# Separate PSUM banks for two Hyena chains, a later transpose, early merge gates and later filter sums

**Profile.** One profiled execution on the slowest core, in us unless ns is written; L12 is line 12 of the kernel. 1 busy time (PEld: TensorE's weight loads), 2 busy tenths in 40 slices (PEclk: granted clock), 3 DMA queues, 4 the chain that ended last, 5 costly groups with the idle time before them and its releaser, 6 DMA issues.

```text
span 3114.0 us, 42078 instructions; the slowest of 8 cores (3075.8 to 3114.0 us)
## 1 busy us (share of the span) xinstructions
PE 2734.2 (88%) x14666; PEld 1437.1 (46%) x14904; DVE 1400.9 (45%) x2854; ACT 982.1 (32%) x1989; POOL 297.2 (10%) x408
## 2 busy tenths in 40 slices
PE   5787699998677777599999988999999999999898
PEld 2444344444344444345555443555555555544343
DVE  4556646566556565522222255555555555400102
ACT  3444445555222212111111133444444444300101
POOL 2223200000112222100000000000000000000000
PEclk9877799999888888799999999999999999999999
DMA  9773256564633334043333642333333333576977
GB/s 191 148 142 101 74 101 105 94 124 82 130 75 65 65 77 97 14 82 61 62 61 75 147 147 98 55 68 55 68 55 68 55 68 55 114 128 114 198 143 211
DMA packets 58638, 301.50 MB, mean 97 GB/s; under 512 B 5995, under 2 KB 17803, under 8 KB 27836
## 3 DMA queue, kind: packets, MB, share of 16 engines
q0 software_dynamic: 31536, 208.88, 38.7%
q1 hardware_dynamic: 26892, 89.91, 8.8%
HBM read 470.88 MB, written 36.75 MB: 163 GB/s over the span
## 4 chain that ended last, share of the span: by engine, by line
PE 73%; DVE 12%; DMA 5%; issue 5%; ACT 4%; POOL 1%; DVEq 0%; ACTq 0%; SPq 0%; POOLq 0%
PE pb L1642 24%; PE pb L1722 10%; PE pb L1523 9%; PE pb L1050 8%; PE pb L1324 5%; PE pb L1531 4%; PE pb L819 2%; PE pb L1416 2%; PE pb L1569 2%; DMA xg0x<-xmd 2%; DVE ocv0x L1285 2%; PE pb L880 1%; PE pb L1450 1%; PE pb L757 1%; DMA kscr<-Kst 1%
## 5 line engine op out<-in xcount | busy, mean ns | idle before, releaser
L1642 PE MATMUL pb<-h,ring 128*128 128x512 bf16 (+1 forms) x4141 | 762.2, 344 | 19.0 <-DVE h L805 8.9
L1642 PEld LDWEIGHTS pb<-h,ring 128*128 128x128 bf16 x4224 | 414.8, 98 | 365.4 <-issue 17.4
L1050 PE MATMUL pb<-ring,hT 128*128 128x512 bf16 x1241 | 289.6, 386 | 16.7 <-ACT Gn L1071 12.8
L1523 PE MATMUL pb<-hT,ring 128*128 128x512 bf16 (+1 forms) x1504 | 282.3, 344 | 1.7
L1324 PE MATMUL pb<-hT,ring 128*128 128x512 bf16 (+1 forms) x1128 | 241.8, 371 | 10.4 <-DVE modT L768 5.7
L1722 PE MATMUL pb<-ring,actB 128*128 128x512 bf16 x979 | 223.5, 382 | 5.9 <-DMA ring<-wdn 4.8
L1523 PEld LDWEIGHTS pb<-hT,ring 128*128 128x128 bf16 x1536 | 150.6, 98 | 128.2 <-issue 2.5
L1050 PEld LDWEIGHTS pb<-ring,hT 128*128 128x128 bf16 x1280 | 123.7, 99 | 154.3 <-issue 26.1
L1324 PEld LDWEIGHTS pb<-hT,ring 128*128 128x128 bf16 x1152 | 119.5, 105 | 118.0 <-issue 46.5
L1569 PE MATMUL pb<-ring,merged 128*128 128x512 bf16 x625 | 143.4, 388 | 19.7 <-DVE h L798 11.7
L1651 ACT ACTIVATE uraw<-pb 128x512 f32<-128x512 f32 (+1 forms) x264 | 137.5, 521 | 70.8 <-DVE ob L1285 32.8
(11 more groups left out here) (407 smaller groups left out, 3669.3 us busy)
## 6 DMA issues: line engine op xcount, KB each, us to landing
ring<-wada POOLq DMA_DIRECT2D x48, 1024.0 KB, 14.0
ring<-wup POOLq DMA_DIRECT2D x44, 1024.0 KB, 8.0
ring<-wdn POOLq DMA_DIRECT2D x40, 1024.0 KB, 9.8
ring<-wqkvg POOLq DMA_DIRECT2D x16, 1024.0 KB, 16.9
ring<-wmg POOLq DMA_DIRECT2D x16, 1024.0 KB, 8.2
kscr<-Kst SPq DMA_DIRECT2D x8, 1280.0 KB
ring<-whyA POOLq DMA_DIRECT2D x8, 1024.0 KB, 11.2
ring<-wmb POOLq DMA_DIRECT2D x16, 512.0 KB, 8.9
```

The costliest lines, as they stand in the source:

```text
L1050: S.op("pe", lambda e: e.matmul(pbank[bank][:, :], hT[:, kc, ti * 128:(ti + 1) * 128], wv[:, kc % 8, :], start=(kc == 0), stop=(kc == 15)) ...
L1523: S.op("pe", lambda e: e.matmul(pbank[b0 + i_][:, 0:n_], wg[:, kc, i_ * 128:(i_ + 1) * 128], hT[:, kc, c0:c0 + n_], start=(kc == 0), stop= ...
L1642: S.op("pe", lambda e: e.matmul(ps, wv[:, kc, p * 128:(p + 1) * 128], h2[:, kc, c0:c0 + n_], start=(kc == 0), stop=(kc == 15)), r=wb + [h2 ...
```

**Timings so far.**

| what | before |
|---|---|
| median time, us | 3112.95 |
| profiled execution, its own time, us | 3115.03 |
| span of its slowest core (core 2), us | 3114.0 |
| TensorE matmul busy | 2734.2 us (88%) |
| VectorE busy | 1400.9 us (45%) |
| ScalarE busy | 982.1 us (32%) |
| GpSimd busy | 297.2 us (10%) |

**Reference program.**

```python
def hyena_filter_fft(L, ...):
    ...
    h = h * jnp.exp(-t * jnp.abs(decay))          # filter, both directions
    k = jnp.concatenate([h_fwd, zeros, h_bwd[1:][::-1]], axis=0)
    k = k / (jnp.sum(jnp.abs(k), axis=0, keepdims=True) + FILTER_EPS)
    return jnp.fft.rfft(k, axis=0)

def token_mixer(h, ...):
    proj = h @ w_in
    hy = dwconv3(proj[..., :o_ret], hy_short_w)
    x1, x2, v_h = jnp.split(hy, 3, axis=-1)
    z = x1 * fftconv(v_h, kf[:, 0], hb[0])        # order 0
    y_hy = x2 * fftconv(z, kf[:, 1], hb[1])       # order 1
    ...                                           # retention: y_ret
    g_hy, g_ret = jnp.split(sigmoid(proj[..., o_gate:]), 2, axis=-1)
    merged = g_hy * (y_hy @ w_br_hy) + g_ret * (y_ret @ w_br_ret)
    return merged @ w_out
```

**Modification.**

`hy_B` takes its banks from a set of three: 4, 5, 3 for order 1 and 6, 7, 2 for order 0. Within a chain the first set of transposes, the forward results and the inverse results now follow one another in the same two banks. The transposes of the short sequence move from the chain's first step to its second. In the last step (s = 8, one chain, no `hy_A`) four gate projections of the merge's first column block are issued between the chain's steps, and the merge's banks are renumbered to fit. `f1` sums the absolute values two tiles behind instead of one, with a third buffer. The retention weave counts 10 steps for `ret_A` instead of 11.

```diff
-    habs = [p5([128, 512], BF16, f"habs{i}x") for i in range(2)]
+    habs = [p5([128, 512], BF16, f"habs{i}x") for i in range(3)]
...
-            if tt >= 1:
-                nrm(tt - 1)
+            if tt >= 2:
+                nrm(tt - 2)
             yield
+        nrm(NT - 2)
         nrm(NT - 1)
...
-        weave((ret_A(h + 1), 11), (ret_B(h), 13))
+        weave((ret_A(h + 1), 10), (ret_B(h), 13))
...
     def hy_B(cb, o_):
+        b0, b1, b2 = (4, 5, 3) if o_ else (6, 7, 2)
...   # large transposes: bank 2 -> b0
-        for hf in range(2):
-            S.op("pe", lambda e: e.transpose(pbf(3)[...], ab[:, hf, 512:640], ident_b[:]),
-                 r=[ab.b[2 + hf], CB], w=PB(3), sig=(hf == 1))
-        S.op("act", lambda e: e.activation(abT[:, 4, :, :]..., pbf(3)[:, 0:256], AF.Copy), r=PB(3), w=[abT.b[1]])
         yield
         for gp in range(3):
+            if gp == 0:
+                for hf in range(2):
+                    S.op("pe", lambda e: e.transpose(pbf(b2)[...], ab[:, hf, 512:640], ident_b[:]),
+                         r=[ab.b[2 + hf], CB], w=PB(b2), sig=(hf == 1))
+                S.op("act", lambda e: e.activation(abT[:, 4, :, :]..., pbf(b2)[:, 0:256], AF.Copy), r=PB(b2), w=[abT.b[1]])
             if gp < 2:
...
-                    bk = 4 + si
+                    bk = (b0, b1)[si]
...   # short sequence, forward and inverse: bank 3 -> b2
         for eo in range(2):
-            bk = 6 + eo
+            bk = (b0, b1)[eo]
...
+    def mg_gate(wg, wb, i_, g, bank):
+        c0, n_ = CG[g]
+        for kc in range(16):
+            S.op("pe", lambda e: e.matmul(pbank[bank][:, 0:n_], wg[:, kc, i_ * 128:(i_ + 1) * 128], hT[:, kc, c0:c0 + n_],
+                                          start=(kc == 0), stop=(kc == 15)), r=wb + [hT.b[g]], w=PB(bank), sig=(kc == 15))
+    def ahead():
+        for g in range(2):
+            for i_ in range(2):
+                mg_gate(wg0[0], wg0[1], i_, g, 6 * g + i_)
+                yield
...
+        if s == 8:
+            wg0 = w_gate()
+            jobs.append((ahead(), 4))
         weave(*jobs)
...   # merge: gates in banks 0, 1 / 6, 7 and branches in 2, 3 / 4, 5 by turns
-            b0 = par * 4
+            gb, bb = (6, 4) if par else (0, 2)
...
+                if n > 0 or g == 2:
+                    mg_gate(wg, wb, i_, g, gb + i_)
```

More of the change, by code:

```diff
@@ L824, in nrm @@
             om = ones_b if tt in (0, 4, 8, 9) else onesA_b
-            ha = habs[tt % 2]
+            ha = habs[tt % 3]
             first, last = (tt in (0, 8)), (tt in (7, 9))
@@ L840, in f1 @@
             bank = hb[tt % 3]
-            E_, H_, A_ = Et[tt % 3], hts[tt % 2], habs[tt % 2]
+            E_, H_, A_ = Et[tt % 3], hts[tt % 2], habs[tt % 3]
             if tt + 2 < NT:
@@ L1245, in ret_B @@
         to_yret(range(8, 10), 1024)
-    weave((ret_A(0), 11))
+    weave((ret_A(0), 10))
     S.op("pe", lambda e: e.matmul(pbank[6][:, 0:32], nrows[:], ident_f[0:32, 0:32], start=True, stop=True), r=nrows.b + [CB], w=PB(6))
@@ L1400, in hy_B @@
             for hf in range(2):
-                S.op("pe", lambda e: e.transpose(pbf(2)[:, (i * 2 + hf) * 128:(i * 2 + hf + 1) * 128], ab[:, hf, i * 128:(i + 1) * 128], ident_b[:]),
-                     r=[ab.b[hf], CB], w=PB(2), sig=(i == 3 and hf == 1))
-        S.op("act", lambda e: e.activation(abT[:, 0:4, :, :].rearrange("p a b c -> p (a b c)"), pbf(2)[:, :], AF.Copy), r=PB(2), w=[abT.b[0]])
-        for hf in range(2):
-            S.op("pe", lambda e: e.transpose(pbf(3)[:, hf * 128:(hf + 1) * 128], ab[:, hf, 512:640], ident_b[:]),
-                 r=[ab.b[2 + hf], CB], w=PB(3), sig=(hf == 1))
-        S.op("act", lambda e: e.activation(abT[:, 4, :, :].rearrange("p b c -> p (b c)"), pbf(3)[:, 0:256], AF.Copy), r=PB(3), w=[abT.b[1]])
+                S.op("pe", lambda e: e.transpose(pbf(b0)[:, (i * 2 + hf) * 128:(i * 2 + hf + 1) * 128], ab[:, hf, i * 128:(i + 1) * 128], ident_b[:]),
+                     r=[ab.b[hf], CB], w=PB(b0), sig=(i == 3 and hf == 1))
+        S.op("act", lambda e: e.activation(abT[:, 0:4, :, :].rearrange("p a b c -> p (a b c)"), pbf(b0)[:, :], AF.Copy), r=PB(b0), w=[abT.b[0]])
         yield
         for gp in range(3):
+            if gp == 0:
+                for hf in range(2):
+                    S.op("pe", lambda e: e.transpose(pbf(b2)[:, hf * 128:(hf + 1) * 128], ab[:, hf, 512:640], ident_b[:]),
+                         r=[ab.b[2 + hf], CB], w=PB(b2), sig=(hf == 1))
+                S.op("act", lambda e: e.activation(abT[:, 4, :, :].rearrange("p b c -> p (b c)"), pbf(b2)[:, 0:256], AF.Copy), r=PB(b2), w=[abT.b[1]])
             if gp < 2:
@@ L1418, in hy_B @@
                                  r=mG[si].b + [abT.b[0]], w=PB(bk), sig=(it == 3))
-                X, Y, xb, yb, ng = pbank[4][:, :], pbank[5][:, :], PB(4), PB(5), 2
+                X, Y, xb, yb, ng = pbank[b0][:, :], pbank[b1][:, :], PB(b0), PB(b1), 2
             else:
                 for si in range(2):
-                    S.op("pe", lambda e: e.matmul(pbank[3][:, si * 256:(si + 1) * 256], mP[:, si, :], abT[:, 4, :, :].rearrange("p b c -> p (b c)"),
-                                                  start=True, stop=True), r=mP.b + [abT.b[1]], w=PB(3), sig=(si == 1))
-                X, Y, xb, yb, ng = pbank[3][:, 0:256], pbank[3][:, 256:512], PB(3), PB(3), 1
+                    S.op("pe", lambda e: e.matmul(pbank[b2][:, si * 256:(si + 1) * 256], mP[:, si, :], abT[:, 4, :, :].rearrange("p b c -> p (b c)"),
+                                                  start=True, stop=True), r=mP.b + [abT.b[1]], w=PB(b2), sig=(si == 1))
+                X, Y, xb, yb, ng = pbank[b2][:, 0:256], pbank[b2][:, 256:512], PB(b2), PB(b2), 1
             n_ = ng * 256
@@ L1452, in hy_B @@
         rG, rnG = rn[:, cb, o_:o_ + 1], rnn[:, cb, o_:o_ + 1]
[L1453 to L1457, removed]
+        S.op("act", lambda e: e.activation(Es[:, 0:512], pbank[b0][:, :], AF.Copy, scale=rG), r=PB(b0) + rn.b, w=[Es.b[0]])
+        S.op("dve", lambda e: e.scalar_tensor_tensor(Wt[:, 0:1024:2], pbank[b1][:, :], rG, Es[:, 0:512], ALU.mult, ALU.add),
+             r=PB(b1) + rn.b + [Es.b[0]], w=[Wt.b[0]])
+        S.op("dve", lambda e: e.scalar_tensor_tensor(Wt[:, 1023::-2], pbank[b1][:, :], rnG, Es[:, 0:512], ALU.mult, ALU.add),
+             r=PB(b1) + rnn.b + [Es.b[0]], w=[Wt.b[0]])
         gated(0)
@@ L1460, in hy_B @@
         for eo in range(2):
[L1461 to L1464, removed]
+            S.op("pe", lambda e: e.matmul(pbank[b2][:, eo * 128:(eo + 1) * 128], PY[:, 4, eo, :], mP[:, 0, :], start=True, stop=False),
+                 r=[PY.b[2]] + mP.b, w=PB(b2), sig=False)
+            S.op("pe", lambda e: e.matmul(pbank[b2][:, eo * 128:(eo + 1) * 128], QY[:, 4, 1 - eo, :], mP[:, 1, :], start=False, stop=True),
+                 r=[QY.b[2]] + mP.b, w=PB(b2), sig=(eo == 1))
         rP, rnP = rn[:, cb, 2 + o_:3 + o_], rnn[:, cb, 2 + o_:3 + o_]
[L1466 to L1470, removed]
+        S.op("act", lambda e: e.activation(EsP[:], pbank[b2][:, 0:128], AF.Copy, scale=rP), r=PB(b2) + rn.b, w=[EsP.b[0]])
+        S.op("dve", lambda e: e.scalar_tensor_tensor(Wt[:, 1024:1280:2], pbank[b2][:, 128:256], rP, EsP[:], ALU.mult, ALU.add),
+             r=PB(b2) + rn.b + [EsP.b[0]], w=[Wt.b[1]])
+        S.op("dve", lambda e: e.scalar_tensor_tensor(Wt[:, 1279:1024:-2], pbank[b2][:, 128:256], rnP, EsP[:], ALU.mult, ALU.add),
+             r=PB(b2) + rnn.b + [EsP.b[0]], w=[Wt.b[1]])
         gated(1)
@@ L1482, in turns, with w_gate @@
                     yield
+    def mg_gate(wg, wb, i_, g, bank):
[3 more added lines that the diff above has]
+                                          start=(kc == 0), stop=(kc == 15)), r=wb + [hT.b[g]], w=PB(bank), sig=(kc == 15))
+    def w_gate():
+        wt, wb, wi = w_take("wmg", 0)
+        return wt[:].rearrange("p (k n) -> p k n", n=256), wb, wi
+    def ahead():
[3 more added lines that the diff above has]
+                yield
+    wg0 = None
     for s in range(9):
@@ L1506, in build @@
                 S.op("dve", lambda e: e.tensor_tensor(vec[:, wh, v, :], modT[:, m0:m0 + 16, v], gnorm[:, gn_i, :], ALU.mult), r=[CB] + MODB, w=vec.b)
-    S.op("pe", lambda e: e.matmul(pbank[7][0:64, 0:128], vec[:, 2:4, :, :].rearrange("p a b c -> p (a b c)"), ident_f[:], start=True, stop=True),
-         r=vec.b + [CB], w=PB(7))
+    S.op("pe", lambda e: e.matmul(pbank[2][0:64, 0:128], vec[:, 2:4, :, :].rearrange("p a b c -> p (a b c)"), ident_f[:], start=True, stop=True),
+         r=vec.b + [CB], w=PB(2))
     vrow = p5([64, 128], F32, "vrow")
-    S.op("act", lambda e: e.activation(vrow[:], pbank[7][0:64, 0:128], AF.Copy), r=PB(7), w=vrow.b)
+    S.op("act", lambda e: e.activation(vrow[:], pbank[2][0:64, 0:128], AF.Copy), r=PB(2), w=vrow.b)
     S.dma("sp", vscr, vrow[:], r=vrow.b, w=[VSCR])
@@ L1514, in build @@
     for n in range(16):
-        wt, wb, wi = w_take("wmg", n)
-        wg = wt[:].rearrange("p (k n) -> p k n", n=256)
+        if n == 0:
```

(13 more changed lines are left out.)

**Effect.** Change in run time: -2.6%.

| what | before | after |
|---|---|---|
| median time, us | 3111.55 | 3069.49 |
| ratio, with its 95% interval | 1 | 0.9741 [0.9719, 0.9763] |
| profiled execution, its own time, us | 3115.03 | 3027.36 |
| span of core 2, us | 3114.0 | 3017.4 |
| Hyena stage, core 1 / core 2, us | 529.6 / 532.9 | 460.3 / 458.1 |

The two halves of this table do not measure the same: some of the later kernel's runs had a lower clock on one die, which lifts its median, and the ratio leaves them out. By the ratio 3111.55 x 0.0259 = 81 us were gained (74 to 87), which puts the changed kernel at about 3031 us. After the change it holds the four gates as well, and the merge behind it went from 417.7 to 404.1 us.

What follows compares the result with a forecast made beforehand. TensorE sets the Hyena stage's pace but loses time in waits, neither engine full. Gains of 82 less 12 is 70 us, plus 10 gates and 14 filter: 94 us, and 4 for clock; 3015 us, range 2965 to 3065.

Steps and rivals of the forecast that it cites:

- The transposes: Hyena stage: a projection group comes between the last-tile transposes and GpSimd's sums; 33 of 40.8 us of waits gained.
- The private banks: Hyena stage: a private set of three banks removes matmul waits for the other chain; 15, 18 and 16 us gained.
- 12 back to VectorE's queue: Hyena stage: of 82 us of gained waits, 12 us are lost again to VectorE's queue, leaving 70 us.
- strongest way to miss: VectorE's in-order queue becomes the Hyena stage's limit, waits only change names; time stays about 3075 us, not faster by 2%.
- The clock: A fuller TensorE may be granted more than 0.83, or it may come to no gain; only 4 us counted.
- The gates: Four gates move beside the last Hyena chain, where TensorE idles 26.7 of 60 us; 10 us of that filled.
- The filter sums: Filter stage: two steps' delay hides most of the 28.1 and 15.2 us waits for ScalarE's absolute values; 14 us gained.
- The retention weave: Retention stage: the weave's new count was taken as nothing, neither gain nor cost.

**Why the prediction came out as it did.**

The forecast was 3015 us, from 94 us of gained waits and 4 us of clock; 81 us came, about 3031 us. The direction and the place were right. **The main cause of the gain is TensorE's idle time in the Hyena stage: on one core it fell from 153.7 to 87.0 us (146.5 to 88.0 on a core whose trace lacks no matmul), and the stage from 532.9 to 458.1 us. Its largest part is the wait for GpSimd's sums at the head of each order-1 chain: with the short sequence's transposes moved a step on and nothing else, the kernel was 37 us faster (ratio 0.9881, interval 0.9862 to 0.9901), and that wait fell from 40.8 to 5.7 us.**

*The transposes.* 33 us of their 40.8 us of waits for GpSimd's sums were counted as gained. By themselves they gave 37 us. Right: a projection group now stands between them and their source, and the freed time was hardly taken up elsewhere.

*The private banks.* This is the step that failed. The prediction took 49 us of the waits for banks that the other chain still held as gained (15, 18 and 16) and gave "12 back to VectorE's queue", 37 us net. With the banks alone, the bank waits went from 84.9 us to under 9, but new waits came, 35.3 us for VectorE's read of the modulation sums (1.2 us before) and 18.9 us for its result ahead of the order-1 chain, 54 us in all. The kernel gained only 20 us (9 to 30), and TensorE's idle time in the stage fell by 10 us on the core with the complete trace. With banks of their own the chains let TensorE run ahead of VectorE, until it met the next bank that VectorE empties in order. That bank belonged to the projections (`hy_A`): their two banks also carry the modulation sums, and the read that frees the bank, 0.16 us long, stood behind the convolution and the products of both chains. The changed kernel on core 1 (start, us, engine, line):

```profile
1041.96 1.02 PE L766 MATMUL pb<-cpack,mrowL 128*128 128x2 f32 x8 [0.53 <-ACT mrowL L762]
1042.85 3.61 PE L1325 MATMUL pb<-hT,ring 128*128 128x512 bf16 x16
...
1054.78 0.43 DVE L1442 TENSOR_TENSOR QY0x<-Tt2x,Tt1x 128x256 bf16<-128x256 f32 x1
1055.12 0.16 DVE L768 TENSOR_TENSOR modT<-pb,cpack 128x8 f32<-128x8 f32 x1
...
1055.42 6.36 PE L1325 MATMUL pb<-hT,ring 128*128 128x512 bf16 x16 [5.51 <-DVE modT L768]
```

With that read alone moved to ScalarE the kernel became 35 us faster again (ratio 0.9628), though VectorE still did 301 us of work in the stage, now of 424. The prediction had named as its strongest way to miss that VectorE's in-order queue becomes the limit and the waits only change their names; for this part that is what came, but for these 35 us the limit was the place of one short read in that queue and not VectorE's load. The wait for VectorE's next result grew at the same time from 18.9 to 31.8 us; whether load or order makes that one was not tried.

The Trainium skill ("Perfetto Trace Analysis", section "Tensor Engine Instruction (MATMUL, LD_WEIGHTS)") says that ScalarE, VectorE and GpSimd are strict first-in, first-out. This trace agrees: the sums come from the matmuls that began at 1041.96 us, and their read ran at 1055.12 us, behind everything issued before it.

*The clock.* For matmuls that run faster once TensorE is fuller, 4 us were counted; that was too little. TensorE's old work in the stage took 24 us less on one core (379.2 us busy before; 371.1 after, of which 16.1 are the gates), 27 on the one with the complete trace, and the granted clock went from 0.84 to 0.91. With the gates back in the merge the same work was already 15 and 24 us less on these two cores, so part of this gain came from the gates' filling and stands in their gain too. A long wait cost more than its own length. Windows of the kernel before, just behind a wait of 5.71 us that ended at 1286.8 us, and some microseconds on; behind the five engines' busy times stands the clock:

```profile
1286.80:1291.80 5.00, 4.78 (x12) 1.93 (x14) 2.66 (x7) 0.69 (x1) 0.00 (x0) 0.50 0.00 0
1292.20:1297.00 4.80, 4.59 (x24) 1.99 (x23) 1.50 (x2) 0.69 (x1) 1.89 (x1) 1.00 0.00 0
```

Of the same 512-column matmuls one started every 0.43 us in the first window and every 0.215 us in the second: the lower level, 1.2 GHz, and then 2.4 GHz. The Trainium skill ("TensorE: Matmul & The Clock Gate", section "Part 1: The HAM clock gate (the "warmup" mystery)") says that the clock follows how busy TensorE has lately been, between these two levels; the trace agrees, with 0.50 behind the wait and 1.00 in the dense merge of this kernel.

*The gates.* Ten us were counted for the four gate projections that now run beside the last chain. With them back in the merge the kernel took 0.0059 of its time more, 18 us, and Hyena and merge together 14 us more as the mean of the eight cores. Right in kind, somewhat low.

*The filter sums.* Fourteen us were counted from 43.3 us of waits for ScalarE's absolute values, and those fell by 15.9 us. But the first retention projection, behind the filter stage, began only 3.7 us earlier as the mean of six cores (368.3 us against 372.0). The step that a wait's fall is a gain was wrong here: other results were next in line, such as new waits of 6.7 and 3.4 us for the normalised tokens ahead of the transposes. No kernel had this part alone.

*The retention weave.* Its new count of 10 was taken as nothing and cost about 5 us: the retention stretch grew from 375.0 to 379.5 us as the mean of six cores, and was 373.2 us with the old count put back.

The sum came within 16 us partly by luck, because its errors had opposite signs: too much for the banks and the filter sums, nothing for the weave's cost, too little for the clock and the gates.

**What to carry to other kernels.**

When two interleaved chains get buffers of their own, look for the next buffer that the leading engine must wait for, and for who empties it: a short read late in a busy engine's queue can keep back more time than the new buffers bring (here 35 us against 20). Give such a read to an engine with less in its queue; here one place earlier in the same queue gained nothing (ratio 0.9803 against 0.9741), since the chains' products still stood ahead of it. A wait at a chain's head that other work can cover was worth nearly its full length here (40.8 us of waits, 37 us gained), and a wait behind which the clock is lower is worth more than its length.

**What the runs showed of the hardware.**

A wait of TensorE cost half its length once more in the matmuls behind it. In the changed kernel on core 1, 16 matmuls of 512 columns took 3.61 us from 1042.85 us on, and 16 of the same kind took 6.36 us from 1055.42 us on, right behind a wait of 5.51 us: 2.75 us extra. This is why one read, with 35.3 us of waits, could give back about 35 us although 13 us of waiting reappeared elsewhere: with the read on ScalarE, TensorE's idle time in the stage fell by 22.8 us on one core, and its matmuls took 11.2 us less.

Cores of one execution can differ in this with the same program. With the transposes a step on and nothing else, the Hyena stage took 467.8 us on core 3 (TensorE busy 367.0 us, granted clock 0.88) and 489.8 us on core 2 (381.8 us, 0.86). Why these cores differ is open.
